# S5 output and kernel products with four groups side by side in the array, and outputs stored as token rows

### What is the reference?

```python
S_CHANNELS, S_GROUP, S_GROUPS, S_STATE = 256, 16, 16, 64

def mixer_ssm(u, a_re, a_im, b_re, b_im, c_re, c_im, d_skip, log_dt, glu_w, glu_b):
    uf = u.astype(f32).reshape(bsz, s, S_GROUPS, S_GROUP)
...
    abar_re = mag * jnp.cos(lam_im * dt)
    abar_im = mag * jnp.sin(lam_im * dt)
...
    x_re = jnp.einsum('bsgc,gpc->bsgp', uf, bb_re)
    x_im = jnp.einsum('bsgc,gpc->bsgp', uf, bb_im)
...
    _, _, h_re, h_im = lax.associative_scan(combine, (at_re, at_im, x_re, x_im), axis=1)
    y = (jnp.einsum('gcp,bsgp->bsgc', c_re, h_re) - jnp.einsum('gcp,bsgp->bsgc', c_im, h_im)
         + d_skip.reshape(S_GROUPS, S_GROUP) * uf)
    z = jax.nn.gelu(y.reshape(bsz, s, S_CHANNELS))
    return z * jax.nn.sigmoid(z @ glu_w + glu_b)

# in reference(), for each layer
    ya = mixer_dilated(qa, ka, va, q_norm_g[layer], k_norm_g[layer], pos)
    yr = mixer_retention(qr, kr, vr, gr, ret_gn_g[layer], pos)
    yc = mixer_ssm(us, ...)
    h = h + jnp.concatenate([ya, yr, yc], axis=-1) @ w_out[layer]
```

### What was edited?

- The output products: for each group, U (32 columns) and Hs (32 columns) are now the stationary side and Mt and V stream 128 columns. The four groups of a quartet write to partitions 0, 32, 64 and 96 of one bank, so each uses its own 32 columns of the array. The result has chunks on partitions, and a group's (token, channel) as columns.
- The kernel products: groups 4q+k write to partitions 32q to 32q+15 of bank 7, all sixteen into one bank, in the order k outside, q inside. No ScalarE copy stands between them, and the state products no longer wait for K_raw.
- The permutation products and the matrix "swap" go. VectorE multiplies one half's partitions by sinT and writes to the other half's, in two instructions of 64 partitions each, twice a layer. The copy xsb goes too; the products with cosT and sinT read the bank.
- The output is stored by four DMAs in place of eight, as rows of tokens; each contiguous piece is 16 floats, before it was 32. It is read back with tokens on the partitions (zk), turned by four TensorE transposes into bank 3 and copied by ScalarE to zT. These transposes stand in TensorE's order ahead of the attention products and wait for the read.

```diff
...
         U = take("U", GROUPS, NCH)
-        xsb = take("xsb", GROUPS, NCH)
         t1 = take("t1", GROUPS, NCH)
         t2 = take("t2", GROUPS, NCH)
+        zk = take("zk", 2, 256)
         G = take("G", GROUPS, NCH)
...
         assert top[0] <= ARENA, top[0]
+
+        y_rows = lambda j: scr_y.rearrange("(t k) (q j c) -> j k q t c", k=NCH, j=4, c=GC)[j]
+        y_part = lambda j: G[NCH * j:NCH * (j + 1), :, :].rearrange("p a b -> p (a b)").rearrange(
+            "p (q t c) -> p q t c", q=4, c=GC)
...
                 sp.wait_ge(gelu_ready, l + 1)
-                for t in range(1, CH, 2):
-                    dst = scr_y.rearrange("(g c) (s k) -> s c g k", c=GC, k=NCH)[t]
-                    sp.dma_start(dst, G[GC * t:GC * (t + 1), :, :]).then_inc(y_out_sp, 16)
+                for j in range(1, 4, 2):
+                    sp.dma_start(y_rows(j), y_part(j)).then_inc(y_out_sp, 16)
...
                 pool.wait_ge(gelu_ready, l + 1)
-                ysb = G
-                for t in range(0, CH, 2):
-                    dst = scr_y.rearrange("(g c) (s k) -> s c g k", c=GC, k=NCH)[t]
-                    pool.dma_start(dst, ysb[GC * t:GC * (t + 1), :, :]).then_inc(y_out, 16)
-                pool.wait_ge(y_out, 8 * CH * (l + 1))
-                pool.wait_ge(y_out_sp, 8 * CH * (l + 1))
-                pool.dma_start(zT.rearrange("p f s k -> p f (s k)"),
+                for j in range(0, 4, 2):
+                    pool.dma_start(y_rows(j), y_part(j)).then_inc(y_out, 16)
+                pool.wait_ge(y_out, 4 * CH * (l + 1))
+                pool.wait_ge(y_out_sp, 4 * CH * (l + 1))
+                pool.dma_start(zk,
                                scr_y.rearrange("(f p) n -> p f n", p=P)).then_inc(z_in, 16)
...
                     s.activation(Kall[0:GC, 4 * q:4 * q + 4, :, :].rearrange("p g a b -> p (g a b)"),
-                                 PB[6 + q % 2][0:GC, :], ACT.Copy).then_inc(K_raw, 1)
+                                 PB[7][32 * q:32 * q + GC, :], ACT.Copy).then_inc(K_raw, 1)
                 blk(l, 2 if l else 3)
...
+                act.wait_ge(zT_ps, l + 1)
+                s.activation(zT.rearrange("p f a b -> p (f a b)"), PB[3], ACT.Copy).then_inc(zT_ready, 1)
                 for j in range(2):
...
                 dve.wait_ge(x_ps, l + 1)
-                v.tensor_copy(flat(xsb), PB[6]).then_inc(x_sb, 1)
-                dve.wait_ge(x_sb, l + 1)
                 dve.wait_ge(rot_ready, l + 1)
-                lk.add(v.tensor_tensor(flat(t1), flat(xsb), flat(cosT), ALU.mult))
+                lk.add(v.tensor_tensor(flat(t1), PB[6], flat(cosT), ALU.mult))
+                for lo, to in ((0, 64), (64, 0)):
+                    lk.add(v.tensor_tensor(flat(t2)[to:to + 64], PB[6][lo:lo + 64], flat(sinT)[lo:lo + 64], ALU.mult))
                 if l:
                     low_l(BASE[l] + 8)
-                dve.wait_ge(perm_ps, 2 * l + 1)
-                lk.add(v.tensor_tensor(flat(t2), PB[7], flat(sinT), ALU.mult))
                 lk.wait()
-                lk.link(v.tensor_tensor(flat(t1), flat(t1), flat(t2), ALU.add))
+                lk.link(v.tensor_tensor(flat(t1), flat(t1), flat(t2), ALU.subtract))
                 if l:
-                    dve.wait_ge(y_out, 8 * CH * l)
-                    dve.wait_ge(y_out_sp, 8 * CH * l)
+                    dve.wait_ge(y_out, 4 * CH * l)
+                    dve.wait_ge(y_out_sp, 4 * CH * l)
                 v.tensor_tensor_scan(flat(G), flat(mg), flat(t1), 0.0, ALU.mult, ALU.add).then_inc(scan_ready, 1)
...
                 lk.add(v.tensor_tensor(flat(t1), flat(G), flat(cosT), ALU.mult))
+                for lo, to in ((0, 64), (64, 0)):
+                    lk.add(v.tensor_tensor(flat(t2)[to:to + 64], flat(G)[lo:lo + 64], flat(sinT)[lo:lo + 64], ALU.mult))
                 low_l(BASE[l] + 10)
-                dve.wait_ge(perm_ps, 2 * l + 2)
-                lk.add(v.tensor_tensor(flat(t2), PB[6], flat(sinT), ALU.mult))
                 lk.wait()
-                v.tensor_tensor(Hs[:, :, 1:NCH + 1], t1, t2, ALU.subtract).then_inc(hs_ready, 1)
+                v.tensor_tensor(Hs[:, :, 1:NCH + 1], t1, t2, ALU.add).then_inc(hs_ready, 1)
...
                 dve.wait_ge(sgm_ready, 2 * (l + 1))
-                dve.wait_ge(z_in, 16 * (l + 1))
+                dve.wait_ge(zT_ready, l + 1)
                 steps = lambda w, j: w[:, 6 + j, :].rearrange("p (k s) -> p s k", s=CH)
...
                     last.then_inc(prepT_ps, 1)
-                for q in range(4):
-                    if q < 2:
-                        pe.wait_ge(prepT_ev, 4 * l + 3 + q)
-                    else:
-                        pe.wait_ge(K_raw, 4 * l + q - 1)
-                    for k in range(4):
+
+                pe.wait_ge(prepT_ev, 4 * l + 4)
+                for k in range(4):
+                    for q in range(4):
                         gq = 4 * q + k
-                        last = m(PB[6 + q % 2][0:GC, 128 * k:128 * k + 128], Bb1[:, gq, :],
+                        last = m(PB[7][32 * q:32 * q + GC, 128 * k:128 * k + 128], Bb1[:, gq, :],
                                  V[:, gq, 0:CH, :].rearrange("p a b -> p (a b)"), start=True, stop=True)
-                    last.then_inc(prepT_ps, 1)
+                last.then_inc(prepT_ps, 4)
                 pe.wait_ge(u_in, 16 * CH * (l + 1))
-                pe.wait_ge(K_raw, 4 * l + 3)
                 for gq in range(GROUPS):
...
-                pe.wait_ge(x_sb, l + 1)
-                pe.wait_ge(K_raw, 4 * l + 4)
-                m(PB[7], C("swap"), xsb.rearrange("p a b -> p (a b)"), start=True, stop=True).then_inc(perm_ps, 1)
-
                 def turn_qk(c0, bank):
...
                     block_of(l, 3, 4)
-                pe.wait_ge(scan_ready, l + 1)
-                m(PB[6], C("swap"), G.rearrange("p a b -> p (a b)"), start=True, stop=True).then_inc(perm_ps, 1)
-
                 pe.wait_ge(proj_ready, PR + 12)
...
                 pe.wait_ge(hs_ready, l + 1)
-                for gq in range(GROUPS):
-                    y_ = PB[7][:, NCH * gq:NCH * (gq + 1)]
-                    m(y_, Mt[:, gq, :, :].rearrange("p a b -> p (a b)"), U[:, gq, :], start=True, stop=False)
-                    last = m(y_, V[:, gq, 1:CH + 1, :].rearrange("p a b -> p (a b)"), Hs[:, gq, 0:NCH],
-                             start=False, stop=True)
+                for q in range(4):
+                    for own in (True, False):
+                        for j in range(4):
+                            gq = 4 * q + j
+                            y_ = PB[7][NCH * j:NCH * (j + 1), 128 * q:128 * q + 128]
+                            if own:
+                                last = m(y_, U[:, gq, :], Mt[:, gq, :, :].rearrange("p a b -> p (a b)"),
+                                         start=True, stop=False, skip_group_check=True)
+                            else:
+                                last = m(y_, Hs[:, gq, 0:NCH], V[:, gq, 1:CH + 1, :].rearrange("p a b -> p (a b)"),
+                                         start=False, stop=True, skip_group_check=True)
                 last.then_inc(y_ps, 1)
...
                     last.then_inc(ry_ps, 1)
+
+                pe.wait_ge(z_in, 16 * (l + 1))
+                pe.wait_ge(PT_ready, 4 * (l + 1))
+                for f in range(2):
+                    for t in range(NT):
+                        last = tr(PB[3][:, 256 * f + 128 * t:256 * f + 128 * t + 128],
+                                  zk[:, t, 128 * f:128 * f + 128], ident)
+                last.then_inc(zT_ps, 1)
...
-                pe.wait_ge(z_in, 16 * (l + 1))
+                pe.wait_ge(zT_ready, l + 1)
                 gw = R(l, "gluw", 2, 256)
```

More of the change, by code:

```diff
@@ L51 @@
 for _name, _n in (("ident", 128), ("mhalf", 16), ("mone", 16), ("euler", 16), ("sg", 2),
-                  ("swap", 128), ("tri", 128), ("ones", 128), ("iota", 128),
+                  ("tri", 128), ("ones", 128), ("iota", 128),
                   ("cosA", 16), ("sinA", 16), ("cosR", 64), ("sinR", 64), ("count", 384), ("mask", 384),
@@ L57 @@
 NCONST = _at
-NFIRST = CO["swap"][0]
+NFIRST = CO["tri"][0]
 PO = {}
@@ L81, in constants @@
     put("ident", np.eye(P))
-    put("swap", np.eye(P)[(p + 64) % P])
     put("tri", p[:, None] < p[None, :])
@@ L300, in trunk @@
             sem("prepT_ps"), sem("prepT_ev"), sem("K_raw"), sem("K_ready"), sem("toep_in"))
[L301 to L304, removed]
+        x_ps, scan_ready, hs_ready, y_ps = sem("x_ps"), sem("scan_ready"), sem("hs_ready"), sem("y_ps")
+        gelu_ready, y_out, z_in = sem("gelu_ready"), sem("y_out"), sem("z_in")
+        y_out_sp, zT_ps, zT_ready = sem("y_out_sp"), sem("zT_ps"), sem("zT_ready")
         glu_ps, sgm_ready, mixS_ready = sem("glu_ps"), sem("sgm_ready"), sem("mixS_ready")
```

### What does the profiler show before the change?

One profiled execution on the slowest core, in us unless ns is written; L12 is line 12 of the kernel. 1 busy time (PEld: TensorE's weight loads), 2 busy tenths in 40 slices (PEclk: granted clock), 3 DMA queues, 4 the chain that ended last, 5 costly groups with the idle time before them and its releaser, 6 DMA issues.

```text
span 1476.6 us, 19664 instructions
## 1 busy us (share of the span) xinstructions
PE 1409.7 (95%) x7119; PEld 1192.2 (81%) x7119; DVE 1175.4 (80%) x1040; ACT 951.0 (64%) x839; POOL 157.9 (11%) x194
## 2 busy tenths in 40 slices
PE   7889899999998899999999999999999999999994
PEld 6777899998787688888878888888888887888883
DVE  5885578454575798988888898889898898889884
ACT  5433544344453677877787787787787777778772
POOL 4931437000300100000000000000000000000001
PEclk9979999999989999999999999999999999999997
DMA  7533577784642899999999999999999999999992
GB/s 280 179 73 98 181 235 253 248 261 145 173 123 79 303 390 387 338 388 396 385 341 394 396 336 396 396 333 395 394 351 383 395 388 349 394 390 342 395 380 102
DMA packets 201216, 449.07 MB, mean 304 GB/s; under 512 B 10224, under 2 KB 33232, under 8 KB 201008
## 3 DMA queue, kind: packets, MB, share of 16 engines
q1 hardware_dynamic: 198320, 441.24, 82.2%
q0 software_dynamic: 2848, 7.21, 2.0%
HBM read 427.85 MB, written 19.40 MB: 303 GB/s over the span
## 4 chain that ended last, share of the span: by engine, by line
PE 81%; DVE 7%; DMA 4%; POOL 3%; ACT 3%; issue 1%; SPq 0%; ACTq 0%; POOLq 0%; DVEq 0%
PE psum L1507 25%; PE psum L1509 25%; PE psum L1508 25%; DVE llo L1009 2%; PE psum L1821 2%; DVE wlo L1333 1%; DMA ringA<-in_ffn_w_down 1%; DMA ringA<-in_ffn_w_gate 1%; ACT whi L935 1%; PE psum L1618 1%; PE psum L1617 1%; DMA par<-in_params 1%; ACT lhi L788 1%; ACT L935 1%; DMA ya<-scratch_rows,row 0%
## 5 line engine op out<-in xcount | busy, mean ns | idle before, releaser
L1333 DVE TENSOR_TENSOR wlo<-ringM,whi 128x2048 fp32r<-128x2048 f32 x240 | 547.7, 2292 | 87.5 <-ACT whi L935 87.5
L935 ACT ACTIVATE whi<-ringM 128x2048 fp32r<-128x2048 f32 x240 | 458.3, 1915 | 91.2 <-PE psum L1509 91.1
L1507 PE MATMUL psum<-whi,xgh 128*128 128x512 f32 x896 | 354.4, 396 | 6.6 <-DVE wlo L1333 6.6
L1509 PE MATMUL psum<-whi,xgl 128*128 128x512 f32 x896 | 349.4, 390 | 0.0
L1508 PE MATMUL psum<-wlo,xgh 128*128 128x512 f32 x896 | 348.7, 389 | 0.0
L1333 DVE TENSOR_TENSOR wlo<-ringA,whi 128x2048 fp32r<-128x2048 f32 x96 | 219.4, 2291 | 16.6 <-ACT whi L935 16.0
L1009 DVE TENSOR_TENSOR llo<-ringA,lhi 128x1024 fp32r<-128x1024 f32 x122 | 147.0, 1247 | 103.8 <-ACT lhi L788 103.4
L788 ACT ACTIVATE lhi<-ringA 128x1024 fp32r<-128x1024 f32 x122 | 122.6, 1055 | 160.2 <-PE psum L1509 121.3
L1507 PEld LDWEIGHTS psum<-whi,xgh 128*128 128x128 f32 x896 | 168.3, 188 | 42.7 <-DVE wlo L1333 9.6
L1509 PEld LDWEIGHTS psum<-whi,xgl 128*128 128x128 f32 x896 | 168.2, 188 | 35.9
L935 ACT ACTIVATE whi<-ringA 128x2048 fp32r<-128x2048 f32 x96 | 184.1, 1917 | 19.9 <-PE psum L1509 19.9
(11 more groups left out here) (278 smaller groups left out, 1741.8 us busy)
## 6 DMA issues: line engine op xcount, KB each, us to landing
ringM<-in_moe_w_up SPq DMA_DIRECT2D x96, 1024.0 KB, 8.9
ringM<-in_moe_w_down SPq DMA_DIRECT2D x80, 1024.0 KB, 7.8
ringM<-in_moe_w_gate SPq DMA_DIRECT2D x64, 1024.0 KB, 8.8
ringA<-in_moe_w_gate SPq DMA_DIRECT2D x48, 1024.0 KB, 7.7
ringA<-in_moe_w_down SPq DMA_DIRECT2D x32, 1024.0 KB, 8.5
ringA<-in_w_in SPq DMA_DIRECT2D x20, 1024.0 KB, 5.1
ringA<-in_moe_w_up SPq DMA_DIRECT2D x16, 1024.0 KB, 6.4
ringA<-in_ffn_w_gate SPq DMA_DIRECT2D x11, 1024.0 KB, 6.6
```

The lines of the kernel that those rows point to most:

```text
L935: s.activation(whi[:, mt % RS, :], ringM[mt % RM], ACT.Copy).then_inc(whi_ready, 1)
L1333: v.tensor_tensor(wlo[:, mt % RS, :], ringM[mt % RM], whi[:, mt % RS, :].bitcast(F32), ALU.subtract).then_inc(wlo_ready, 1)
L1507: m(o, ah, bh, start=start, stop=False, skip_group_check=True)
L1509: return m(o, al, bh, start=False, stop=stop, skip_group_check=True)
```

### What were the times without the change?

| what | before |
|---|---|
| time, median of 3 runs | 1474.42 us (1473.09 to 1481.16) |
| time of the profiled execution | 1478.42 us |
| its span | 1476.6 us |
| PE busy | 1409.7 us (95%) |
| DVE busy | 1175.4 us (80%) |
| ACT busy | 951.0 us (64%) |
| POOL busy | 157.9 us (11%) |
| DMA traffic | 449.07 MB, mean 304 GB/s |

### What was expected?

The mixer stages, where TensorE, ScalarE, VectorE and an HBM round trip take turns, were taken to set the gain: 3.1 + 0.8 + 2.2 + 0.4 = 6.5 us off 1474.4, so 1468 us, range 1462 to 1476.

### What happened to the run time?

Change in run time: +0.3%.

| | before | after |
|---|---|---|
| median of 20 runs each | 1474.66 us (1471.63 to 1481.16) | 1479.22 us (1471.85 to 1484.70) |
| ratio | | 1.003, 95% interval 1.0018 to 1.0041 |
| profiled execution, its span | 1478.42 us, 1476.6 us | 1480.40 us, 1478.6 us |
| PE busy | 1409.7 us | 1396.5 us |
| granted clock, mean of the span | 0.978 | 0.971 |

The kernel became slower by 0.3%, about 4.4 us by the ratio, where 6.5 us less was forecast. TensorE is busy for 13 us less and the whole takes longer.

A forecast was written before the change was run, and what follows sets the result against it.

The forecast's parts named there:

- Kernel products four side by side: Layer 1 kernel products: one bank, no copy, four in about 1.1 us; state products start near 393.5, 3.1 us sooner.
- No permutation product: Layer 1, path to the output products: dropping the permutation product gives about 0.8 of its 1.02 us.
- Output products no longer hold up the GELU: Both mixers: GELU moves up by ScalarE's idle time less extra VectorE passes, 3.5 us (layer 0) and 1.7 us (layer 1).
- Stores in twice as many pieces: Behind the GELU: stores in twice the pieces, half as long, take perhaps 1.5 us more than about 4.5 us.
- A tail behind the GELU: Stores, read back, turns through sigmoid: 1.3 us charged per layer as a guess, leaving gains of 2.2 and 0.4 us.
- The strongest way to the other side: Clock stays 0.50 from layer 0's output products through gate products, plus slow 64-byte stores: about 1483 us; slower 0.10.

### Why was the prediction wrong?

The main cause of the outcome: in the changed kernel TensorE stands idle for 2.5 us (layer 0) and 2.7 us (layer 1) ahead of the turns of z, the four transposes that wait for the stored outputs to come back. Behind this wait the attention products, the gate products and part of the first w_out products run at half of TensorE's clock (granted clock 0.50 from 118 to 126 us, before 1.00). With eleven idle products in that wait and nothing else changed, the way from the turns to the first w_out product fell from 13.3 to 9.0 us in layer 0, and the kernel's ratio to before from 1.003 (1.0018 to 1.0041) to 0.9985 (0.9966 to 1.0004), some 6.6 us. The rows of layer 0 say the same: eight gate instructions took 3.73 us against 1.95 us, the attention pairs 0.64 against 0.39 us.

Point by point:

- Kernel products four side by side, 3.1 us sooner for layer 1's state products: right, though the first comparison that shows it is luck. They took 1.07 us (1.1 was estimated), and the state products started at 393.45 us instead of 396.60. But layer 0 had ended 2.4 us later by then, and a dip of the clock worth about 2.3 us was in the profile before and not in the one after; the two nearly cancel. The sound figure is from the run with the output products, the stores and the read back put back as before, which had the same dip: counted from layer 0's last addition, its state products started 3.2 us sooner than in the kernel before.
- No permutation product, 0.8 us: right. From the state products to the first output product of layer 1 it was 31.3 us before and 30.5 us after. (In the run with the output path put back it was 32.0 us, with a dip of the clock on the way.)
- Output products no longer hold up the GELU, so that it moves up by ScalarE's idle time less one or two VectorE passes: right. The forecast was 3.5 us in layer 0 and, with the kernel and permutation products, 5.6 us in layer 1. Measured were 3.8 us, and in layer 1 8.7 us counted from layer 0's last addition, or 6.4 without the dip's 2.3. Side by side the products were four times as fast at equal clock: eight instructions in 0.22 us where two took 0.22 us, in 0.43 us where two took 0.43 us at half clock.
- Stores in twice as many pieces, 1.5 us longer: nearly right. From the GELU's end to the issue of the read it was 5.74 and 5.60 us, before 4.35 and 4.46 us, so 1.4 and 1.1 us more.
- A tail behind the GELU longer by 1.3 us per layer, put down as a guess: this is the step that failed. The distance from the GELU's start to the first w_out product grew by 5.9 us in both layers, from 17.0 to 22.9 us. With the wait filled by idle products it was 18.5 us, so 1.5 us longer: at full clock the guess was about right, and the missing 4.4 us per layer are the clock. Another 1.6 and 2.9 us went into the w_out blocks that follow, part of them at half clock; the forecast had no term for these.
- The strongest way to the other side was that the clock stays at half behind the shorter output products, with 1483 us. It came nearest to what happened, and "slower" had a chance of only 0.10, but its account was not quite this either: the clock did come back behind the output products (retention pairs of 0.39 us up to 113.0 us) and fell again at the wait for the read back. With idle products behind the output products and the wait left open, it still fell: 0.57 in the stretch 118 to 126 us, ratio 1.0018 (0.9997 to 1.0038).

The order itself, turns and their wait ahead of the attention products, costs less than what it does to the clock. With the turns moved behind the attention products the ratio was 0.9971 (0.9953 to 0.9989), 1469.03 us, close to the 1468 us that were forecast for the change. In its profile the distance was 17.4 and 16.7 us; of the 5.5 and 6.2 us won against the changed kernel, 4.4 are the clock by the run with idle products, and 1.1 and 1.8 us the order.

The profile of before could have pointed at it. There the products of the attention scores, of retention and of attention followed the output products without a gap (109.6 to 120.5 us) and kept TensorE busy while the outputs travelled, and the clock was back at 1.00 ahead of the attention products. The change put the turns, which need the outputs, into the middle of this row of work. The forecast had no price for the clock behind that new wait: attention products of 2.6 us and gate products of 1.9 us were left as they were, and took 5.0 and 3.7 us.

The Trainium skill, "TensorE: Matmul & The Clock Gate", section "HAM oscillation — how this bites in real kernels", describes products that wait for data between bursts and start each burst at the reduced rate. This trace agrees in layer 1, where the four turns behind a wait of 2.7 us took 1.11 us against 0.66 at full clock. It does not in every case: with idle products behind the output products, layer 0's turns behind the wait took 0.66 us, and the clock fell only 1.6 us into the burst.

The Trainium skill, "TensorEngine Tiling (Array Packing)", section "Performance Considerations", advises to swap the sides and use four column tiles where the streamed side has 32 columns. This trace agrees, with the factor of four above for the products alone. What that is worth to the whole kernel is not settled: with the attention products in the wait the ratio was 0.9971 (0.9953 to 0.9989), with the output products as before it was 0.9986 (0.9967 to 1.0004), and the intervals overlap.

What stays open: the single profiles have clock dips in other places, and the medians moved less than the sum of the local gains; that the first explains the second was not shown. With the wait filled, by idle or by attention products, the clock still fell for 3.3 to 3.7 us in the w_out block of one layer, and what sets that was not found. Nor was it for the dip of the kernel before in 350 to 388 us (0.91), which was also in the run with the output path put back (0.91) and, weaker, in the two runs with one hole filled (0.96), and not in the changed kernel. The run with both holes filled had full clock up to the first w_out product in both layers and yet a ratio of 0.9996 (0.9975 to 1.0016), which can't be told apart from 0.9985. The smaller stored pieces of 64 bytes with the new products were not priced by themselves.

### What carries over to other kernels?

Before shortening TensorE's work ahead of a round trip through memory, ask what TensorE will do during that trip: price the products behind it at both clock levels, 1.2 and 2.4 GHz. Where a new wait appears in TensorE's order, put independent products in it (here the attention products, worth about 0.6% against the changed kernel by the two ratios) before counting any gain. And compare rows of the same shape before and after: if their mean duration has changed, look at the granted clock first. Count times from a point that both kernels share, as a dip elsewhere in one profile can hide or feign a gain.

### What did the runs show of the hardware?

A wait of 2.5 us, with retention products at full clock directly ahead of it (pairs of 0.39 us up to 113.0 us), was followed by products at half clock for over 8 us, though TensorE was busy for all of the 8 us from 118 to 126. Filling a hole of 4.2 us some 8 us earlier, half in layer 0 and wholly in layer 1, did not prevent it; filling the wait itself did for the attention and gate products, in both layers.

Idle time is not needed for a fall, though. In the kernel before, layer 1's output products fell to half clock at about 431.9 us, with no gap on TensorE in the 5 us ahead:

```profile
431.57 0.39 PE L1618 MATMUL psum<-Hs,V 128*128 128x32 f32 x2
...
432.52 0.61 PE L1617 MATMUL psum<-U,Mt 128*128 128x32 f32 x2
```

And float32 output products with 32 stationary columns, four side by side, took 3.4 us for 64 instructions, in place of 13.7 us one after the other with the sides the other way round, at the same granted clock of 0.50. The kernel products, whose shapes stayed the same, took 1.07 us for 32 instructions, where 16 took 1.92 us.
